# A two-layer diffusion trunk: attention units turned in bf16, pooled branch inside attention, squares of the second norm added in pairs by GpSimd, last norm without GpSimd

**Trace summary.** One profiled execution on the slowest core, in us unless ns is written; L12 is line 12 of the kernel. 1 busy time (PEld: TensorE's weight loads), 2 busy tenths in 40 slices (PEclk: granted clock), 3 DMA queues, 4 the chain that ended last, 5 costly groups with the idle time before them and its releaser, 6 DMA issues.

```text
span 1297.6 us, 22319 instructions; the slowest of 8 cores (1295.6 to 1298.0 us)
## 1 busy us (share of the span) xinstructions
PE 1208.6 (93%) x7416; PEld 607.4 (47%) x7416; DVE 548.4 (42%) x986; ACT 547.7 (42%) x794; POOL 146.4 (11%) x215
## 2 busy tenths in 40 slices
PE   2799989899999999999999988999999999999995
PEld 1444456554444444444445444655444444444445
DVE  1358847556311111112345884765631111121346
ACT  2584699957411111101157568995741111111112
POOL 2012420000010000000010242000000000000005
PEclk9999999999999999999999998999999999999998
DMA  9864345433074643133342332543215232323315
GB/s 179 200 140 79 66 59 86 79 58 52 16 122 72 96 67 65 33 51 57 55 66 58 74 66 50 89 77 66 49 17 92 39 66 36 62 45 52 55 29 195
DMA packets 33897, 94.60 MB, mean 73 GB/s; under 512 B 5504, under 2 KB 11008, under 8 KB 33024
## 3 DMA queue, kind: packets, MB, share of 16 engines
q0 software_dynamic: 24336, 75.41, 36.4%
q1 hardware_dynamic: 9456, 17.78, 4.1%
HBM read 158.09 MB, written 10.49 MB: 130 GB/s over the span
## 4 chain that ended last, share of the span: by engine, by line
PE 78%; ACT 7%; DVE 6%; DMA 4%; issue 4%; DVEq 0%; ACTq 0%; POOL 0%; POOLq 0%; SPq 0%
PE PS L828 29%; PE PS L855 10%; PE PS L811 6%; PE PS L788 6%; PE PS L651 5%; PE PS L539 5%; ACT ARENA L1058 4%; PE PS L865 4%; PE PS L635 3%; PE PS L555 2%; PE PS L900 2%; DMA RING<-w_ada 2%; DMA RING<-w_in 2%; PE PS L571 1%; DVE ARENA L1303 1%
## 5 line engine op out<-in xcount | busy, mean ns | idle before, releaser
L828 PE MATMUL PS<-HY,RING 128*128 128x512 bf16 x1728 | 374.6, 379 | 1.2 <-DVE ARENA L1502 1.2
L828 PEld LDWEIGHTS PS<-HY,RING 128*128 128x128 bf16 x1728 | 168.7, 98 | 204.3 <-issue 2.5
L1502 DVE TENSOR_TENSOR ARENA<-PS,XB 128x512 bf16<-128x512 f32 x132 | 84.5, 685 | 329.2 <-PE PS L828 271.1
L1073 ACT ACTIVATE XB<-PS 128x512 bf16<-128x512 f32 x132 | 70.7, 596 | 356.4 <-PE PS L828 315.9
L1058 ACT ACTIVATE ARENA<-PS,NBA 128x1024 bf16<-128x1024 f32 x176 | 186.4, 1113 | 15.9 <-PE PS L636 15.0
L936 ACT ACTIVATE SQ<-X 128x512 bf16<-128x512 f32 (+1 forms) x118 | 70.6, 614 | 205.1 <-DVE X L1495 173.0
L1495 DVE SCALAR_TENSOR_TENSOR X<-PS,MOD,X 128x512 f32<-128x512 f32 x90 | 67.4, 750 | 165.3 <-PE PS L865 127.9
L539 PE MATMUL PS<-HY,RING 128*128 128x512 bf16 x528 | 123.9, 383 | 5.3 <-DVE TMPF L1298 2.5
L855 PE MATMUL PS<-ARENA,RING 128*128 128x512 bf16 x576 | 126.3, 379 | 1.9 <-DVE ARENA L1502 1.4
L651 PE MATMUL PS<-ARENA 128*128 128x129 bf16 x1408 | 109.9, 223 | 0.3 <-ACT ARENA L1058 0.3
L651 PEld LDWEIGHTS PS<-ARENA 128*128 128x128 bf16 x1408 | 82.2, 99 | 36.2 <-issue 33.8
(11 more groups left out here) (168 smaller groups left out, 1223.8 us busy)
## 6 DMA issues: line engine op xcount, KB each, us to landing
RING<-w_ffn_in POOLq DMA_DIRECT2D x44, 512.0 KB, 6.3
RING<-w_ada POOLq DMA_DIRECT2D x36, 512.0 KB, 7.4
RING<-w_in POOLq DMA_DIRECT2D x17, 512.0 KB, 7.2
RING<-w_ffn_out POOLq DMA_DIRECT2D x16, 512.0 KB, 6.1
X<-xin SPq DMA_DIRECT2D x6, 1024.0 KB, 9.4
RING<-w_out POOLq DMA_DIRECT2D x8, 512.0 KB, 8.3
yout<-X SPq DMA_DIRECT2D x8, 512.0 KB, 4.7
ARENA<-w_ada POOLq DMA_DIRECT2D x6, 512.0 KB, 25.8
```

The source lines that it names most:

```text
L828: ins = e.matmul(PS[:, base + t, :], slot[:, k, jj * 128:jj * 128 + 128], HY[:, k, tile(t)], start=(k == 0), stop=(k == 7))
L1073: e.activation(out=XB[:, b, :], in_=PS[:, psum.bank(key), :], func=AF.Silu).then_inc(*psum.empty(key))
L1502: e.tensor_tensor(out=ACTB[:, j, tile(t)], in0=PS[:, psum.bank(key), :], in1=XB[:, len(ffn_done) % 3, :], op=ALU.mult).then_inc(*psum.empt ...
```

**Starting point.**

| | before |
|---|---|
| median of 3 executions | 1302.13 us (1301.48 to 1367.4) |
| profiled execution, its own time | 1299.72 us |
| its span on the slowest core | 1297.6 us |
| spans of the cores | 1295.6 to 1298.0 us |
| granted TensorE clock | 0.988 to 0.995 |
| PE busy | 1208.6 us (93%) |
| DVE busy | 548.4 us (42%) |
| ACT busy | 547.7 us (42%) |
| POOL busy | 146.4 us (11%) |
| chain that ended last | PE 78%, ACT 7%, DVE 6%, DMA 4%, issue 4% |

**Computes.**

```python
h = rms_norm(x, norm1_g[l]) * (1.0 + sc1) + sh1
p_pool, p_q, p_k, p_v, p_uv = jnp.split(h @ w_in[l], SPLITS, axis=-1)
pooled = multiscale_pool(p_pool).reshape(B, L, N_POOL_GROUPS, POOL_GROUP)
y_a = jnp.einsum('blgc,gcd->blgd', pooled, w_pool[l]).reshape(B, L, POOL_WIDTH) * pool_scale[l]
# q1, q2, k1, k2: 4 heads of 64, rotated; keys and values behind 256 cached ones (sample)
p = softmax(q1 @ k1.T / 8) - lam * softmax(q2 @ k2.T / 8)
y_b = p @ v
y_b = (rms_norm(y_b, subln_g[l]) * (1.0 - lam_init)).reshape(B, L, ATTN_WIDTH)
y_c = chunk_spatial_gating(p_uv, sgu_norm_g[l], w_sgu[l], b_sgu[l])
x = x + g1 * (jnp.concatenate([y_a, y_b, y_c], axis=-1) @ w_out[l])
h2 = rms_norm(x, norm2_g[l]) * (1.0 + sc2) + sh2
gate, up = jnp.split(h2 @ w_ffn_in[l], 2, axis=-1)
x = x + g2 * ((jax.nn.silu(gate) * up) @ w_ffn_out[l])
```

**Patch.**

- The turn of a unit reads bf16 and is a plain bf16 matmul with a bf16 identity. VectorE writes the bf16 when it scales, by blocks, and multiplies the head norm's gain there (a row loaded in each layer), so that the eviction behind the turn is a copy.
- The six matmuls of the pooled branch move from before attention into its steps 0, 2, 4, 7, 8 and 18; VectorE evicts them instead of ScalarE. The first scores are issued ahead of the last rotation and the last sums of the score bound.
- In the second norm GpSimd adds the squares of two blocks of features; TensorE sums only the pairs, and does so three groups behind the projection instead of two. The DMAs of the first four feed-forward pieces stand behind sums in GpSimd's order.
- In the last norm ScalarE multiplies the gain for the last two blocks, and VectorE does the scaling that GpSimd did.

```diff
-    ADA_MM = dict(zip((3, 15, 27, 39, 51, 60, 70, 80), range(8, 24, 2)))
-    ADA_TURN = dict(zip((5, 17, 29, 41, 53, 62, 72, 82), range(8, 24, 2)))
+    ADA_MM = dict(zip((3, 13, 25, 37, 49, 61, 70, 80), range(8, 24, 2)))
+    ADA_TURN = dict(zip((5, 17, 29, 41, 53, 63, 72, 82), range(8, 24, 2)))
+    POOLED_AT = dict(zip((0, 2, 4, 7, 8, 18), [(j, t) for j in range(2) for t in range(NT)]))
...
-            U.update(out=end, square=end + 3.5, root=end + 7, scale=end + 8.6, turn=end + 11, y=end + 12.5)
+            U.update(out=end, square=end + 3.5, root=end + 7, scale=end + 8.6, turn=end + 11, y=end + 11.9)
...
+    OSB = TMPF[:].rearrange("p b n -> p (b n)").bitcast(BF16).rearrange("p (i c n) -> p i c n", i=2, c=16)[:, :, 8:12, :]
     OS = TMPF[:].rearrange("p b n -> p (b n)").rearrange("p (i c n) -> p i c n", i=2, c=8)
...
-            e.wait_ge(*act_sq.at((tag, t, m)))
-            ins = e.matmul(PS[:, stat_bank(tag, t), :], ONES[:], SQB[state["sq"] % 4], start=(m == 0), stop=(m == 7))
+            pairs = tag[0] == "n2"
+            if pairs and m % 2 == 0:
+                state["sq"] += 1
+                return
+            if pairs:
+                e.wait_ge(*pool_sq.at((tag, t, m)))
+            else:
+                e.wait_ge(*act_sq.at((tag, t, m)))
+            ins = e.matmul(PS[:, stat_bank(tag, t), :], ONES[:], SQB[state["sq"] % 4], start=(m == pairs), stop=(m == 7))
             state["sq"] += 1
             if m < 7:
                 ins.then_inc(*pe_sq.up((tag, t, m)))
...
+        def pooled_mm(l, j, t):
+            key = ("pm", l, j, t)
+            for w in psum.take(key, 7):
+                e.wait_ge(*w)
+            e.wait_ge(*dve_pool.at((l, j)))
+            e.matmul(PS[:, 7, :], WPBD[:, l * 2 + j, :], POOLED[:, j, tile(t)], start=True, stop=True).then_inc(*psum.fill(key))
+
...
             for blk in range(4):
-                ins = e.transpose(PS[:, 7, blk * 128:(blk + 1) * 128], OS[:, i % 2, blk, :], IDF[:])
+                ins = e.matmul(PS[:, 7, blk * 128:(blk + 1) * 128], OSB[:, i % 2, blk, :], IDB[:], start=True, stop=True)
             ins.then_inc(*psum.fill(key))
...
-            while waiting:
-                rope(waiting.pop())
-
-            for j in range(2):
-                for t in range(NT):
-                    e.wait_ge(*dve_pool.at((l, j)))
-                    bk = next_bank()
-                    key = ("pm", l, j, t)
-                    for w in psum.take(key, bk):
-                        e.wait_ge(*w)
-                    e.matmul(PS[:, bk, :], WPBD[:, l * 2 + j, :], POOLED[:, j, tile(t)], start=True, stop=True
-                             ).then_inc(*psum.fill(key))
-            while sums:
-                bound_sums(*sums.pop(0))
-
             for cc in range(2):
                 e.wait_ge(*cv_in[cc].at(l))
             e.wait_ge(*const_ck.at(l))
             e.wait_ge(*v_ones.at(l))
             scores(l, 0)
+            while waiting:
+                rope(waiting.pop())
             scores(l, 1)
+            while sums:
+                bound_sums(*sums.pop(0))
             for g in range(len(STEPS)):
                 if g + 2 < len(STEPS):
                     scores(l, g + 2)
                 for n in PV_AT[g]:
                     pv(l, n)
+                if g in POOLED_AT:
+                    pooled_mm(l, *POOLED_AT[g])
                 if g == 6:
                     bound_turn(l, 1, 7)
-                if g == 12:
+                if g == 9:
                     bound_spread(l, 1, 7)
                 if g in ADA_MM:
                     ada(l, ADA_MM[g], 7)
...
                 for k in range(8):
-                    if k == 4 and g >= 2:
-                        stat(("n2", l), *WO[g - 2])
+                    if k == 4 and g >= 3:
+                        stat(("n2", l), *WO[g - 3])
...
-            late = [WO[23], WO[22]]
+            late = [WO[23], WO[22], WO[21]]
...
+            if tag[0] == "n2" and m % 2 == 0:
+                return pool_sq.at((tag, t, m + 1))
...
+        def gained(m, s):
+            lo, hi = STRETCH[s]
+            e.activation(out=xs(m, lo, hi), in_=xs(m, lo, hi), func=AF.Copy, scale=SVT[:, 48 + m:49 + m]).then_inc(*act_gain.up((m, s)))
...
-            for j in range(2):
-                for t in range(NT):
-                    key = ("pm", l, j, t)
-                    e.wait_ge(*psum.full(key))
-                    e.activation(out=POOLED[:, j, tile(t)], in_=PS[:, psum.bank(key), :], func=AF.Copy,
-                                 scale=SVT[:, 56 + 2 * l + j:57 + 2 * l + j]).then_inc(*psum.empty(key))
+            e.wait_ge(*dve_pool.at((l, 1)))
             for g in range(len(STEPS)):
                 exp(l, g)
-                if g == 9:
+                if g == 8:
                     bound_root(l, 1)
...
                 sq(NF, m, s)
+                gained(m, s)
...
             e.wait_ge(*act_rstd.at((NF, s)))
-            e.wait_ge(*dve_acc.at(("gained", 7, s)))
+            e.wait_ge(*dve_acc.at(("gained", 5, stretch_tile(s))))
+            e.wait_ge(*act_gain.at((7, s)))
...
+        def gain_row(l):
+            e.wait_ge(*grow_in.at(l))
+            e.tensor_scalar(out=GROW, in0=GROW, scalar1=1.0 - lam_init(l), scalar2=None, op0=ALU.mult).then_inc(*dve_grow.up(l))
...
             e.wait_ge(*act_rz.at((l, ROOT_OF(i))))
-            e.tensor_tensor(out=OS[:, b, 0:4, :], in0=OS[:, b, 0:4, :],
-                            in1=RZ[:, b, 16:20].unsqueeze(2).to_broadcast([128, 4, 128]), op=ALU.mult).then_inc(*dve_o.up((l, i, "scaled")))
+            e.wait_ge(*dve_grow.at(l))
+            for blk in range(4):
+                ins = e.scalar_tensor_tensor(out=OSB[:, b, blk, :], in0=OS[:, b, blk, :], scalar=RZ[:, b, 16 + blk:17 + blk], in1=GROW,
+                                             op0=ALU.mult, op1=ALU.mult)
+            ins.then_inc(*dve_o.up((l, i, "scaled")))
 
         def unit_y(l, U):
             i = U["i"]
             e.wait_ge(*psum.full(("yb", l, i)))
-            e.tensor_scalar(out=HY[:, 2 + U["h"], U["y0"]:U["y0"] + 512], in0=PS[:, 7, :], scalar1=GSUB[:, l:l + 1],
-                            scalar2=None, op0=ALU.mult).then_inc(*psum.empty(("yb", l, i)))
+            e.tensor_copy(out=HY[:, 2 + U["h"], U["y0"]:U["y0"] + 512], in_=PS[:, 7, :]).then_inc(*psum.empty(("yb", l, i)))
...
+        def ev_pooled(l, j, t):
+            key = ("pm", l, j, t)
+            e.wait_ge(*psum.full(key))
+            e.tensor_scalar(out=POOLED[:, j, tile(t)], in0=PS[:, 7, :], scalar1=SVT[:, 56 + 2 * l + j:57 + 2 * l + j],
+                            scalar2=None, op0=ALU.mult).then_inc(*psum.empty(key))
...
-            todo = [(-1, bound_max, (l, 1)), (6.2, bound_prod, (l, 1)), (9.2, bound_neg, (l, 1)), (12.2, bound_bias, (l, 1))]
+            todo = [(-1, bound_max, (l, 1)), (5.5, gain_row, (l,)), (6.2, bound_prod, (l, 1)), (8.6, bound_neg, (l, 1)), (8.9, bound_bias, (l, 1))]
...
+            todo += [(g + 0.1, ev_pooled, (l, j, t)) for g, (j, t) in POOLED_AT.items()]
...
             if s > 0:
                 resid_last(6, s)
+                scaled(s - 1, (0,))
             resid_last(7, s)
             add_squares(NF, 6, s, 15 + 2 * s)
-            gained(6, s)
-            gained(7, s)
             if s > 0:
-                scaled(s - 1, (0,))
+                scaled(s - 1, (1,))
         scaled(4)
...
+        def pair_sum(l, m, t):
+
+            n = SQ_BEFORE[l] - 24 + 8 * t + m
+            tag = ("n2", l)
+            e.wait_ge(*act_sq.at((tag, t, m)))
+            e.tensor_tensor(out=SQB[n % 4], in0=SQB[(n - 1) % 4], in1=SQB[n % 4], op=ALU.add).then_inc(*pool_sq.up((tag, t, m)))
+
         in_slot = [None] * RING_SLOTS
         for key, src, nk in pieces:
+            if key[0] in ("gate", "up") and key[2] < 2:
+                n = 2 * key[2] + (key[0] == "up")
+                if n == 0:
+                    for t in range(2):
+                        for m in (1, 3, 5, 7):
+                            pair_sum(key[1], m, t)
+                pair_sum(key[1], 2 * n + 1, 2)
             if key in (("in", 0, 3), ("in", 1, 7)):
                 l = key[1]
                 if l == 0:
...
-        for s in range(4):
-            lo, hi = STRETCH[s]
-            e.wait_ge(*act_rstd.at((NF, s)))
-            e.wait_ge(*dve_acc.at(("gained", 7, s)))
-            for m in range(4, 8):
-                ins = e.tensor_tensor(out=xs(m, lo, hi), in0=xs(m, lo, hi), in1=rstd(NF, s), op=ALU.mult)
-            ins.then_inc(*pool_y.up(s))
...
+            e.wait_ge(*dve_pool.at((l, 1)))
+            e.dma_start(out=GROW, in_=subln[l]).then_inc(*grow_in.up(l))
         for s, (lo, hi) in enumerate(STRETCH):
             for half in range(2):
                 ks = slice(4 * half, 4 * half + 4)
-                if half == 1 and s < 4:
-                    e.wait_ge(*pool_y.at(s))
-                else:
-                    e.wait_ge(*dve_y.at((s, half)))
+                e.wait_ge(*dve_y.at((s, half)))
```

(17 more changed lines are left out.)

**Effect.** Run time went down by 1.4%.

The changed kernel takes 1283.6 us (median of 4 executions), the kernel before 1302.1 us. The ratio is 0.9855 with a 95% interval of 0.9833 to 0.9877: 1.2 to 1.7% faster. In one of its four executions the cores of one die were granted a lower clock (0.81 to 0.82) and it took 1486.4 us; the ratio leaves it out, and likewise the 1367.4 us of the kernel before. The profiled spans of the eight cores fell from 1295.6 to 1298.0 us to 1278.3 to 1282.8 us.

The account below looks back on a forecast made before the run. The prediction took TensorE to bound most of the kernel and ScalarE to hold attention. Its terms, 7.2 + 3 + 5.0 - 1 + 1 = 15.2 us off 1302.1, gave 1287 us, range 1279 to 1299 us.

Parts of the forecast that it names:

- The approach to attention: Ahead of attention: without six evictions on ScalarE, exponentials start about 3.6 us sooner per layer, 7.2 us in all.
- the step that credits the gain to the evictions alone: Before the first exponential: six pooled evictions of 3.6 us leave ScalarE's order, gaining 7.2 us over both layers.
- the early issue: Ahead of attention: the first scores are issued earlier; mentioned without a size of its own.
- Attention itself: Inside attention: bf16 turns save time only where exponentials wait for TensorE, 1.5 us a layer, 3 us.
- The 8 us: Turns of 24 units: four take 0.59 us in float32, a quarter microsecond in bf16, saving some 8 us of TensorE.
- The output projection: Output projection, paced by TensorE: half of 48 statistics matmuls go, 24 x 0.21 = 5.0 us gained.
- The feed-forward: Start of feed-forward: first weights issued some 3 us later behind GpSimd's sums, first tile's root a group later; 1 us lost.
- The last norm: Last norm: moving GpSimd's work to VectorE and gains to ScalarE roughly balances; shorter waits between stretches gain 1 us.
- nothing is gained at the very end: End of the last norm: no gain where VectorE scales the last stretch once the root is there.

**Why the prediction was right, and where a step of it missed.**

The prediction said 1287 us, in a range of 1279 to 1299; measured were 1283.6 us. The main cause of the gain is the handover into attention: ScalarE no longer has six evictions ahead of its first exponential, and TensorE issues the first scores earlier, so that the first exponential comes 3.3 us sooner in the first layer and 5.1 in the second. That is 8.4 of the 17.1 us between the profiles; with both moves undone (pooled matmuls and evictions ahead of attention again, the first scores behind the last rotation and sums) the kernel took 1291.2 us. The output projections give 5.6 us, attention 3.2, the last norm 2.1, and the feed-forward takes 2.1 back.

**The approach to attention.** The prediction gave 7.2 us: six evictions of 0.6 us leave ScalarE's way in each layer, and the first exponential comes 3.6 us sooner. Measured were 3.3 and 5.1 us. The sum was near, but the step that credits the gain to the evictions alone missed. In the second layer, from the first value matmul to the first exponential and from there to the output projection, the kernel with both moves undone took 106.4 and 101.1 us. With the pooled branch moved inside attention the stretches are 103.3 and 103.5, so 3.2 us come off ahead, near the 3.6 said, and 2.4 come back inside. With the first scores early as well they are 101.8 and 101.3: 1.5 us less ahead and 2.2 less inside. The prediction had neither a price for the six matmuls inside attention nor a term for the early issue, which it took as an aside. In device time, the pooled branch inside with the first scores behind the last rotation and sums took 1291.8 us, the pooled branch ahead with the scores early 1293.1; only both together gave 1283.6. While ScalarE still has 3.6 us of evictions, earlier scores only wait for it, and once it has none, late scores are what it waits for. The kernel with the pooled branch ahead and the scores early was slowed by its own choice of banks, by 1.4 us a layer at most.

**The clock, which the prediction left out.** In the kernel before, all eight cores ran TensorE at the lower level (1.2 GHz) for 3.4 or 6.8 us at the start of attention in both layers. The mean granted clock of the ten microseconds behind the second layer's first exponential was 0.70 on core 5, after ten microseconds in which TensorE was busy for 7.1 and waited 2.3 us for the evictions. In the changed kernel it is 1.00 there, and TensorE was busy for 9.4 of the ten microseconds ahead. Five of its eight cores in the second layer and six in the first show no low clock in attention at all. Counted over cores and layers, the start of attention had the lower clock in 63 of 64 cases in the four kernels with the evictions ahead or the scores late, and in 2 of 64 in the changed kernel and the three variants of it that start attention as it does. With only the first scores put back behind the last rotation and sums, eight PV matmuls took 1.04 us instead of 0.63 and attention took 2.2 us more a layer; the one core that kept its full clock at the start of the second layer took 101.8 us, the other seven 102.7 to 103.8. The 2 of 64 price it best. They are two cores in the second layer of the kernel that sums the second norm's squares singly again, and against its other six cores, with nothing else different, 3.4 us of the lower clock at the start made attention 1.2 to 1.5 us longer (102.5 and 102.6 us against 101.1 to 101.3). TensorE had been as busy ahead of it on these cores as on the others (9.4 of ten microseconds), so the order makes the fall rare, and does not exclude it. The Trainium skill, "TensorE: Matmul & The Clock Gate", part 1, states two clocks, 1.2 GHz for an idle TensorE and 2.4 GHz for a busy one, set by how busy it has been; the traces show the same two levels, and the lower one mostly behind the less busy stretches.

**Attention itself.** The prediction counted 3 us, as its share of 8 us that the bf16 turns save on TensorE; attention became 3.2 us shorter, but that it came out so near is partly luck. The 8 us were mis-sized: a unit's four float32 turns were counted at 0.59 us and four in bf16 at a quarter, while between dense matmuls they took 0.44 and 0.22, and TensorE's time for all 24 units fell from 15.0 to 9.3 us, by 5.7. With float32 turns put back attention is 1.2 and 1.1 us longer, so the turns are 2.3 us of the 3.2. The rest is a balance of things that the prediction did not count. The full clock gives 1.2 us or more a layer. The six pooled matmuls take TensorE's time inside attention, 2.3 us a layer; this was not exchanged by itself. And with the evictions ahead and the scores late again, thus without these two, attention was still 2.8 and 1.9 us shorter than in the kernel before, of which the turns explain 1.2 and 1.1: what the other 1.6 and 0.8 us are was not tried (the modulation matmuls and the steps of the score bound have moved too). That ScalarE holds attention is shown: with ScalarE instead of VectorE evicting inside attention, it grew by 3.1 and 3.4 us, 2.5 and 2.7 on cores that kept their full clock, of 3.6 put in, and the kernel took 1289.8 us. That VectorE has room is shown by the same pair.

**The output projection.** Predicted 5.0 us, from 24 statistics matmuls of 0.21; measured 5.6. Without the pairs it is 2.6 us longer in each layer. A sum of bf16 squares on GpSimd took 1.20 us, not the 1.46 of its other sums, and was hidden by the group more, except for a wait of 1.2 us for the first sum, where the kernel before waited 1.4 us for a square.

**The feed-forward.** Predicted was a loss of 1 us in all; the gate and up matmuls lost 1.2 and 0.9 us. This is the term of the sum that was mis-sized, by a factor of two. The pairs account for 1.2 of the 2.1: without them the stretches are 0.7 and 0.5 us shorter. What TensorE waits for there is the late weights, 0 to 1.2 us by core. The other 0.5 and 0.3 us are at least in part a line that the prediction did not mention, `state["fb"] = 3`, which sets the counter of the PSUM banks back at the start of each layer. With it TensorE waits 1.0 to 1.2 us for an eviction in the second layer's gate and up matmuls, on all eight cores of every kernel that has it, and without it (the kernel before, and the one with both moves undone) on none. Of the two kernels with the pooled branch ahead, the one that sets the counter back took 229.6 to 229.9 us there on cores that did not wait for weights, the one that does not 229.2 to 229.4. No kernel exchanged this line alone.

**The last norm.** Predicted 1 us, measured 2.1: 0.8 between the stretches, 1.6 behind the last matmul, less 0.35 ahead of them. The prediction said that nothing is gained at the very end, and this step missed. VectorE's first scaling of the last stretch does start no sooner (3.1 us behind the last matmul before, 3.2 after), and the last store is issued no sooner either (5.5 and 5.6 us behind the last matmul). But from there to the end it took 5.9 us and takes 4.2, so the 1.6 us lie in the stores, whose median from issue to landing went from 4.5 to 3.6 us on core 5. The two stores issued ahead of the last stretch's two left 3.0 and 3.5 us behind the last matmul before, and leave 0.4 us ahead of it and 2.2 behind it now. That these earlier stores leave the queues emptier for the last ones fits, but was not tested by an experiment.

**What to carry to other kernels.**

Where one engine hands a stage to another, look at both sides of the handover together: the work that stands ahead of the first dependent instruction, and the issue time of what it needs. Undone singly, each of the two moves here cost as much as both. And read the granted clock in the ten microseconds behind a thin stretch of TensorE, not only the wait itself: with the first scores late the wait added 1.5 us ahead of attention, and the clock another 2.2 us in a stage in which nothing had been changed. Read it core by core: cores of one kernel that differ in it alone give its price without a further run.

**What the runs showed of the hardware.**

- TensorE's granted clock fell to the lower level behind thin stretches without a long gap: with the scores late the longest wait of TensorE around the second layer's first scores was 1.1 us, in the kernel before 2.3 us, and both were followed by a stretch at 1.2 GHz. It also fell on two cores of one kernel that were as busy ahead of it (9.4 of ten microseconds) as the six on which it did not.
- A short spell at the lower clock costs by where it falls. In the changed kernel three cores had 3.4 us of it some 16 to 17 us into the second layer's attention, and their attention took 102.0 us against 101.1 to 101.4 on the others; at its start, where the exponentials follow each other without a gap, 3.4 us of it cost 1.2 to 1.5 us (102.5 and 102.6 us against 101.1 to 101.3 in the kernel without the pair sums).
- Four float32 turns of 128x128 held TensorE for 0.44 us between dense matmuls and for 0.44 to 0.59 us in attention, four bf16 matmuls of the same size for 0.22 and 0.38 us.
- GpSimd added two bf16 tiles of 128x512 in 1.20 us on average (median 1.16), and float32 ones into bf16 in 1.46 us (median 1.26, at most 2.84).
